# Query weights packed with the preceding chunk's keys and asked for three chunks ahead, in a decoder step with gathered experts

### Which function is being tuned?

```python
xn = rmsnorm(x); z = xn @ W_in
y_conv = conv_module(z)        # GLU, causal depthwise conv of width 31, LayerNorm, swish
y_hgrn = gated_recurrence(z)   # HGRN2, 4 heads
y_fox  = forgetting_attention(z)   # 8 heads x 64
m = sum_b sigmoid(G_b xn) * (y_b @ W_branch[b])
h = x + m @ W_out
# experts: 8 heads, product keys, top 16 of each head, 16384 experts
q = rmsnorm(h) @ wq                      # 1024 -> 16 chunks of 128
s = einsum('thpd,hpnd->thpn', q, keys)   # each chunk with its own 128x128 keys
top, eidx = product_key_top16(s)
hid = einsum('td,thkd->thk', xn2, u[eidx])
y = h + einsum('thk,thkd->td', gelu(hid) * softmax(top), v[eidx])
out = rmsnorm(y)
```

### Which lines change?

The keys of chunk c now travel with the query weights of chunk c + 1 (the last chunk carries its own as well). So the scores of chunk c read the buffer of the next chunk, chunk c is released one chunk earlier, and three chunks instead of two are asked for before the norm; from then on the request stands one chunk further ahead. In groups two and three the first three attention weight chunks are asked for before the other loads of their stage, and the waits that stood there move into `fox_begins`, which several engines call. In the third group the first conv weights are asked for before the two halo loads; the halo loads count on one semaphore, and the first conv now waits for both.

```diff
@@ -847,8 +847,10 @@
                     sp.wait_ge(v_z, after(28 * g + unit.z + 1))
             elif il < 40:
                 sp.wait_ge(o_ps, after(8 * g + il - 31))
+            elif il == 40:
+                sp.wait_ge(q_ps, after(16 * g + 1))
             else:
-                sp.wait_ge(s_ps, after(16 * g + il - 39))
+                sp.wait_ge(s_ps, after(16 * g + (il - 40 if il < 55 else 16)))
 
         def owner(of, il):
             for unit in of.filled:
@@ -864,6 +866,9 @@
             if g:
                 eng.wait_ge(s_ok, after(16 * g))
                 eng.wait_ge(q_ok, after(16 * g))
+                for j in range(3):
+                    eng.wait_ge(xn_stored[j], after(16 * g))
+                eng.wait_ge(h_stored, after(16 * 3 * g))
             if g == 2:
                 eng.wait_ge(row_free, after(summed(last_use[RING + 1] + 1, False)))
                 eng.wait_ge(exp_ok, after(DB))
@@ -887,11 +892,10 @@
                 for dst, src in ((row_coef, "c_rows"), (heads, "c_heads"), (causal, "c_causal")):
                     sp.dma_start(dst[:], io[src]).then_inc(f_consts, 16)
             else:
+                for u in range(3):
+                    yield from weights(sp, BASES[g] + u, io["w_fox"][rows(u), :], KD * P, plan.at(0) - 7)
                 yield plan.at(0) - 6
                 fox_begins(sp, plan)
-                for j in range(3):
-                    sp.wait_ge(xn_stored[j], after(16 * g))
-                sp.wait_ge(h_stored, after(16 * 3 * g))
                 sp.wait_ge(f_stored, after(16 * fox_stores(g, 0)))
                 sp.wait_ge(cs_stored, after(16 * 2))
                 sp.dma_start(cg[:, :], io["cs_scratch"][:, off:end]).then_inc(fc_loaded, 16)
@@ -906,7 +910,7 @@
                             sp.wait_ge(used, after(i))
                             sp.dma_start(w_fox[u][:, :], io["w_fox"][rows(3 * i + u), :]).then_inc(fw_loaded[u], 16)
                 else:
-                    for u in range(3):
+                    for u in range(3 if i else 0):
                         yield from weights(sp, BASES[g] + 3 * i + u, io["w_fox"][rows(3 * i + u), :], KD * P, plan.at(i) - 7)
                     yield plan.at(i) + 5
                     sp.wait_ge(fpv, after(plan.unit(i, 0)))
@@ -1252,6 +1256,11 @@
         def trunk_sp(sp, plan):
             g = plan.g
 
+            def conv_weights(unit):
+                for v in range(2):
+                    yield from weights(sp, chunk_of(plan, unit) + v, io["w_conv"][(2 * unit.n + v) * P:(2 * unit.n + v + 1) * P, :], KD * P, unit.slot - 8)
+
+            yield from conv_weights(plan.one("C", 0))
             if g == 2:
                 for i in range(2):
                     yield plan.start - 2
@@ -1263,8 +1272,8 @@
             for unit in plan.filled:
                 k = chunk_of(plan, unit)
                 if unit.kind == "C":
-                    for v in range(2):
-                        yield from weights(sp, k + v, io["w_conv"][(2 * unit.n + v) * P:(2 * unit.n + v + 1) * P, :], KD * P, unit.slot - 8)
+                    if unit.n:
+                        yield from conv_weights(unit)
                     if g == 2 and unit.n >= 2:
                         yield unit.slot
                         sp.wait_ge(glu_ok, after(4 * g + unit.n))
@@ -1283,7 +1292,8 @@
                 return weights(sp, FIRST[g] + 32 + cc, io["w_outs"][cc * P:(cc + 1) * P, :], 8 * P, due)
 
             def query_weights(c, due):
-                return weights(sp, FIRST[g] + 40 + c, io["w_query"][c * P:(c + 1) * P, :], 9 * P, due)
+                width = 9 * P if c < 15 else 10 * P
+                return weights(sp, FIRST[g] + 40 + c, io["w_query"][c * P:(c + 1) * P, 0:width], width, due)
 
             for cc in range(2):
                 yield from out_weights(cc, plan.out - 8)
@@ -1294,7 +1304,7 @@
                              io["x_all"][t * P:t * P + n, :].rearrange("p (k n) -> p k n", k=KD)).then_inc(x_loaded, 16)
             for cc in range(2, 8):
                 yield from out_weights(cc, plan.out + plan.out_step * (cc - 1))
-            for c in range(2):
+            for c in range(3):
                 yield from query_weights(c, plan.out + plan.out_step * (c + 7))
             yield plan.norm
             sp.wait_ge(res_ok, after(8 * (g + 1)))
@@ -1309,8 +1319,8 @@
                     sp.dma_start(io["xn_scratch"][t * P + half * n:t * P + half * n + n, :].rearrange("p (k n) -> p k n", k=KD),
                                  normed[g][0:n, :, j * P:(j + 1) * P]).then_inc(xn_stored[j], 16)
             for c in range(16):
-                if c + 2 < 16:
-                    yield from query_weights(c + 2, plan.query + plan.query_step * (c + 1))
+                if c + 3 < 16:
+                    yield from query_weights(c + 3, plan.query + plan.query_step * (c + 1))
                 yield plan.query + plan.query_step * c + 10
                 sp.wait_ge(s_ok, after(16 * g + c + 1))
                 first = P if g == 0 else 0
@@ -1404,13 +1414,13 @@
                 last.then_inc(xt_ps, 1)
 
             def scores(c):
-                k = FIRST[g] + 40 + c
+                k, block = (FIRST[g] + 41 + c, KD) if c < 15 else (FIRST[g] + 55, KD + 1)
                 yield plan.query + plan.query_step * c + 6
                 pe.wait_ge(q_ok, after(16 * g + c + 1))
                 if c >= 2:
                     pe.wait_ge(s_ok, after(16 * g + c - 1))
                 for j, t, nj in plan.tiles:
-                    last = pe.matmul(banks[g][2 + c % 2][0:nj, j * P:(j + 1) * P], qT[c % 2][:, j * P:j * P + nj], wst[k % 3][:, KD * P:(KD + 1) * P],
+                    last = pe.matmul(banks[g][2 + c % 2][0:nj, j * P:(j + 1) * P], qT[c % 2][:, j * P:j * P + nj], wst[k % 3][:, block * P:(block + 1) * P],
                                      start=True, stop=True)
                 last.then_inc(s_ps, 1)
 
@@ -1566,7 +1576,7 @@
                 if g < 2:
                     ch(dve.tensor_copy(tails[:, i, :], ext[g][:, full:full + HALO]))
                 else:
-                    dve.wait_ge(halo_loaded, 16 * (i + 1))
+                    dve.wait_ge(halo_loaded, 16 * max(i + 1, 2))
                 if g == 0 and i == 0:
                     dve.wait_ge(consts, after(16 * CONSTS))
                 for j in range(CONV_K):
@@ -2176,8 +2186,9 @@
     out["cache_v"] = a["cache_v"][0].reshape(PHYS * PAGE, 512)
     out["cache_lfT"] = a["cache_logf"][0].transpose(0, 2, 1).reshape(PHYS * 8, PAGE)
     out["page_table"] = a["page_table"].reshape(DB * PAGES)
+    keys = a["peer_keys"][0].reshape(16, P, P).transpose(0, 2, 1)
     out["w_query"] = np.concatenate([a["peer_wq"][0].reshape(KD, P, 16, P).transpose(2, 1, 0, 3).reshape(16 * P, KD * P),
-                                     a["peer_keys"][0].reshape(16, P, P).transpose(0, 2, 1).reshape(16 * P, P)], 1)
+                                     np.roll(keys, 1, 0).reshape(16 * P, P), keys.reshape(16 * P, P)], 1)
     out["peer_uv"] = np.concatenate([a["peer_u"][0], a["peer_v"][0]], 1)
 
     s, t = np.arange(P)[:, None], np.arange(P)[None, :]
```

### What does the profiler show before the change?

How to read it: one execution, slowest core, us unless ns; L and a number is a source line. 1 busy time by engine, 2 the same in 40 slices (tenths; PEclk the granted TensorE clock), 3 DMA queues, 4 the chain that set the end, 5 groups by cost and what they waited for, 6 DMA issues and landing times. The chain is left out here.

```text
span 4469.1 us, 52943 instructions
## 1 busy us (share of the span) xinstructions
PE 3554.8 (80%) x18525; PEld 2679.3 (60%) x18525; DVE 2709.4 (61%) x5686; ACT 2293.3 (51%) x4217; POOL 1423.5 (32%) x1160
## 2 busy tenths in 40 slices
PE   7999799997778998696888777789768566666666
PEld 5666576575666666664555666567756455555554
DVE  3555435316899775634675598698442766756744
ACT  3222111113766464754555477556464676666665
POOL 0000000002334233334444344234331445645553
PEclk9999899998989999897788899999878766666666
DMA  2000222247999899999999999999998999999997
GB/s 81 29 29 29 82 93 73 94 129 269 371 390 385 353 379 350 414 371 375 365 344 399 350 414 408 380 379 418 366 360 287 419 420 421 421 421 421 421 417 316
DMA packets 293636, 1390.04 MB, mean 311 GB/s; under 512 B 35111, under 2 KB 100327, under 8 KB 153093
## 3 DMA queue, kind: packets, MB, share of 16 engines
q0 software_dynamic: 158720, 1143.02, 63.3%
q1 hardware_dynamic: 134669, 243.89, 15.5%
HBM read 1353.22 MB, written 33.95 MB: 310 GB/s over the span
## 5 line engine op out<-in xcount | busy, mean ns | idle before, releaser
L1999 POOL DMA_INDIRECT p_ring<-in_peer_uv,p_idx x806 | 974.9, 1210 | 1369.6 <-PE psum L2018 1250.1
L2096 DVE CUSTOM_DVE_ANT_0 p_ring<-p_ring,p_xn 128x1024 f32<-128x1024 f32 x806 | 980.3, 1219 | 566.4 <-DMA p_ring<-in_peer_uv,p_idx 565.4
L2018 PE MATMUL psum<-ident,p_ring 128*128 128x128 f32 x5944 | 992.1, 323 | 410.8 <-ACT p_ring L2062 410.0
L2018 PEld LDWEIGHTS psum<-ident,p_ring 128*128 128x128 f32 x5944 | 832.2, 168 | 603.4 <-ACT p_ring L2062 520.3
L2062 ACT ACTIVATE p_ring<-p_ring,p_act_w 128x1024 f32<-128x1024 f32 x743 | 853.7, 1149 | 24.3
L2056 ACT ACTIVATE p_gl<-p_hid 128x1 f32<-128x1 f32 x1088 | 217.3, 200 | 1012.5 <-DVE p_hid L2096 1010.3
L1999 POOL DMA_INDIRECT group<-in_peer_uv,p_idx x282 | 371.9, 1319 | 1011.9 <-issue 550.8
L2018 PE MATMUL psum<-ident,group 128*128 128x128 f32 x2112 | 372.9, 336 | 135.8 <-ACT group L2062 135.7
L1349 PE MATMUL psum<-group,t_w 128*128 128x384 f32 (+1 forms) x1344 | 451.1, 480 | 28.6 <-DMA t_w<-in_w_conv 16.3
L2096 DVE CUSTOM_DVE_ANT_0 group<-group,p_xn 128x1024 f32<-128x1024 f32 x282 | 343.3, 1220 | 204.9 <-DMA group<-in_peer_uv,p_idx 202.9
L2018 PEld LDWEIGHTS psum<-ident,group 128*128 128x128 f32 x2112 | 310.9, 175 | 203.9 <-ACT group L2062 182.2
(11 more groups left out here) (332 smaller groups left out, 4476.9 us busy)
## 6 DMA issues: line engine op xcount, KB each, us to landing
t_w<-in_w_merge SPq DMA_DIRECT2D x72, 768.0 KB, 8.2
t_w<-in_w_query SPq DMA_DIRECT2D x48, 576.0 KB, 7.9
group<-in_cache_kT SPq DMA_DIRECT2D x64, 256.0 KB, 7.5
group<-in_cache_v SPq DMA_DIRECT2D x64, 256.0 KB, 3.7
p_ring<-in_peer_uv,p_idx POOLq DMA_INDIRECT x806, 11.6
t_w<-in_w_conv SPq DMA_DIRECT2D x24, 512.0 KB, 7.3
t_w<-in_w_outs SPq DMA_DIRECT2D x24, 512.0 KB, 7.7
t_w<-in_w_fox SPq DMA_DIRECT2D x24, 512.0 KB, 25.4
```

Source lines behind the costliest of these rows:

```text
L1999: pool.indirect_dma_start(row[g], None, io["peer_uv"], bass.IndirectOffsetOnAxis(ap=idx[:, u, c:c + 1], axis=0)).then_inc(row_loaded[g], 16)
L2018: last = pe.matmul(acc[u][:, k * P:(k + 1) * P], row[given[at][0]][:, D + k * P:D + (k + 1) * P], ident[:, :], start=(c == 0 and k % 4 == ...
L2096: dve.tensor_tensor_reduce(out=row[g][:, 0:D], in0=row[g][:, 0:D], in1=xn[:, u, :], scale=1.0, scalar=0.0, op0=ALU.mult, op1=ALU.add, accu ...
```

### What were the times without the change?

| | before |
|---|---|
| time, median of 3 runs | 4466.02 us (4465.64 to 4472.89) |
| profiled execution | 4470.89 us, span 4469.1 us, mean granted TensorE clock 0.846 |
| busy TensorE / VectorE / ScalarE / GpSimd | 80% / 61% / 51% / 32% of the span |
| moved by DMA | 1390.04 MB, mean 311 GB/s |

### What was predicted before the run?

Slots bound the kernel: TensorE's matmuls plus one gathered row free the next gather, so weight waits delay gathers unless transfers saturate. Gains of 28, 7, 12 and 6 us sum to 53, cut to 38 off 4466: 4428 us, range 4402 to 4458.

### What happened to the run time?

The edit saved 1.2% of the run time.

The changed kernel takes 4416.57 us (median, 4412.03 to 4421.57), the kernel before beside it 4469.45 us (4465.64 to 4475.7): a ratio of 0.9884, 95% interval 0.9869 to 0.9899, so 53 us or 1.16% off. The profiled execution took 4421.57 us, span 4419.7 us; the two profiled executions lie 49.3 us apart, a little less than the medians.

The account below looks back on a forecast made before the run.

Parts of the forecast that it names:

- Four us back per pair of chunks (28 us): Third group's query stage: of 20.2 us per pair of chunks, 4 come back, part of the 8.11 us landing; seven pairs.
- Seven us from the first wait: Last group's query stage: the first wait shrinks by about 7 us, as the third chunk is requested before the stores.
- Twelve us from the first two groups: Query stages of the two earlier groups: they hold about 30 of the 77 us of waits; perhaps 12 come back.
- Six us from the leading attention and conv weights: Attention and conv stages: asking for their weights ahead of other loads gives 6 us.
- The discount from 53 to 38 us: Whole kernel: some transfers already run at saturation and landings lengthen as gathers speed up, so 38 of 53 us count.
- the strongest way to the other side: Transfer engines: earlier requests crowd the gathers, landings grow towards 24 us, later rows come later: 4478 us; slower given 0.05.
- the sum without the discount: Whole kernel: the gains from pairs, first wait, two earlier groups and leading weights, 28, 7, 12 and 6, total 53 us.

### Why was the prediction right, and which terms were off?

**The main cause.** The forecast was 4428 us, because each query chunk is asked for one chunk earlier, so that TensorE stops waiting in the query stages and, with it, the gathers that it paces. The kernel went from 4469.45 to 4416.57 us, and the earlier requests are the main cause. With the packing alone, all leading loads undone, it took 4418.66 us; with the leading loads alone 4463.54 us beside 4466.06 for the kernel before. In the third group's query stage the old kernel ran a ring: a chunk is asked for behind the query matmuls of the chunk two before it and the scores and store that follow them, lands 8.1 us later, and only then come its own matmuls, behind which the next request but one stands. Two chunks per turn of 20.2 us is 10.1 us a chunk. With the keys in the next chunk the buffer is free one chunk earlier, three chunks share a turn, and 20.2 / 3 = 6.7 us, an estimate from the old turn, is less than the 7.07 us that TensorE needs for a chunk and its share of gathered rows. So the ring no longer binds and TensorE does: chunks 4 to 15 of that stage land some 3 us or more before their matmuls start, and TensorE is busy in 93.00 of 93 us there.

**Four us back per pair of chunks (28 us): too small, 6.1 per pair.** The pair fell from 20.2 to 14.1 us. A wait of about 3.6 us was removed from each pair, which the forecast had. It left out the second half: behind each such wait TensorE started at the lower of its two clock levels, 1.2 GHz, and 12 records of query matmuls took 5.80 us instead of 3.43. With no wait the clock stays at 1.00 and that 2.4 us comes back as well. Two windows of the kernel before, over the matmuls behind a wait and over those of the next chunk, which had none (length, busy us, granted clock, DMA share, GB/s):

```profile
3321.46:3327.26 5.80, 5.80 (x14) 3.87 (x15) 1.23 (x2) 0.00 (x0) 0.00 (x0) 0.60 0.11 44
3330.83:3334.30 3.47, 3.47 (x15) 2.47 (x15) 0.46 (x1) 2.42 (x6) 0.47 (x1) 1.00 0.99 368
```

The Trainium skill, TensorE: Matmul & The Clock Gate, section "Why this matters for your kernels", advises to leave no long idle gaps between bursts of matmuls, since the clock drops; the trace agrees with 0.60 against 1.00 in these windows and the two durations. In the traces chunks 4 to 15, six pairs and not the seven of the forecast, brought 35.5 us (a lead over the kernel before of 14.4 us at chunk 3, 49.9 at chunk 15).

**Seven us from the first wait: too large, 3.** The lead grew from 11.3 us at the third group's first chunk to 14.4 at chunk 3. The third chunk was on time, but the fourth then stood behind the same stores: it was asked for at 3300.64 us and landed 15.76 us later, and TensorE waited 18.0 us for it where it had waited 18.8 us for the third. The wait had moved on by one chunk.

**Twelve us from the first two groups: about right, 15.** With the packing in the third group alone the kernel took 4433.21 us, with the packing in all three 4418.66; the first of the two also has the leading loads. Of the 77 us of waits, 36 lay in these groups, somewhat more than the 30 of the forecast, and 22.6 are left, all in the second. In the first group the last chunk was the dear one: before, it was asked for 7.3 us after the first gather and landed after 13.1 us, and TensorE started it 12.6 us behind the one before it; now it is asked for 0.7 us after the first gather, lands after 7.2 us, and comes 5.8 us behind the one before it, like all others.

**Six us from the leading attention and conv weights: not seen.** With these leading loads alone the kernel was 2.5 us faster, with an interval that holds zero (ratio 0.9991, 0.9973 to 1.0009). Counted by the gathered rows, which every kernel handles in the same order, the leading conv weights win about 7 us between rows 512 and 576 (218.1 to 218.5 us with them, 222.4 to 228.5 without), but the leading attention weights lose 3 us between rows 0 and 32. Three weight chunks of 512 KB now stand on the sync engine's queue ahead of the bias rows that VectorE needs first. In the changed kernel:

```profile
1058.71 1.40 SPq L834 DMA_DIRECT2D t_w<-in_w_fox  x3
1060.42 0.33 SPq L901 DMA_DIRECT2D group<-cs_scratch  x1
1060.80 1.25 SPq L903 DMA_DIRECT2D group<-kbias_scratch  x2
```

(sync engine's queue: start, us, what), and VectorE's wait there, which is absent in all three kernels without the lead and present in all three with it (3.1 to 3.8 us):

```profile
DVE group L1216 <- DMA group<-kbias_scratch: 3.8, 1, 3.8
```

The first matmul of that attention came 5.9 us earlier, at 1064.6 instead of 1070.5 us, yet VectorE's third gathered row only 0.2 us earlier, where the first had been 3.9 earlier. The rest of what the two should leave, some 4 us, is within what the runs vary.

**The discount from 53 to 38 us: right in one stage, wrong in the one that counts.** It held that some transfers run at saturation already and that landings lengthen as gathers speed up. In the third group's query stage they did not: query loads landed after 7.6 us in the median, where they had taken 8.0, while the stage went from 272 to 374 GB/s and so stayed below the 420 of the tail. In the second group's query stage, at 376 GB/s already, they did. There the median landing went from 9.0 to 16.0 us, by the same window of the two traces, before and then after (busy us by engine, granted clock, DMA share and GB/s; then the query loads issued in it and their median us to landing):

```profile
1866.00:2032.00 166.00, 138.47 (x696) 99.26 (x695) 59.36 (x96) 94.15 (x175) 50.19 (x47) 0.91 0.96 376
t_w<-in_w_query SPq DMA_DIRECT2D x14, 576.0 KB, 9.0
...
1866.00:2032.00 166.00, 143.44 (x748) 103.62 (x747) 61.89 (x101) 99.15 (x187) 52.91 (x50) 0.93 0.99 394
t_w<-in_w_query SPq DMA_DIRECT2D x12, 576.0 KB, 16.0
```

Landings of up to 23.3 us used up the earlier request, and TensorE's wait for query weights there fell only from 27.5 to 22.6 us. That is the strongest way to the other side, requests that crowd the gathers and a time of 4478 us, and in this stage it came about in part; yet the stage still took 165.2 us instead of 174.5.

That the sum without the discount, 53 us, is what was measured is partly luck. The pairs and the first two groups brought some 7.5 and 2.5 us more than forecast, the first wait and the leading loads 4 and 3.5 less; the terms as measured, some from traces and some from runs, add up to about 56.

**What the packing gives beyond the order.** With the old packing, but the third chunk asked for ahead of the norm's stores and each later one ahead of the store of scores instead of behind it, the kernel took 4432.2 us: 34 us off 4466.06 (18 to 41 by the interval), where the packing in all groups took 47 off on the same chip (30 to 66). No run of the one was as fast as the slowest of the other (4426.46 and 4423.43 us). In the third group's query stage the ring of two chunks became some 17 us round and the clock stayed up, but TensorE went on waiting, 12.3 us in ten waits, and chunks came every 8.5 us. The packing takes these waits away, and they are about what it gains beyond the order, 13.5 us.

**Open.** In the trace of the changed kernel the lead of 12.2 us that it has at gathered row 256, in the second group's query stage, is gone at row 416, after the sample attention; with the packing alone 12.9 of 15.6 us stay, with the order alone 7.6 of 16.6, so the leading loads are not needed for such a loss. What decides it wasn't found.

### To carry to other kernels

When buffers are filled from a queue, look for the ring of request, landing, use and release, and divide its time by the chunks under way: as long as that is more than the engine's own time per chunk (here 20.2 / 2 against 7.07 us), the engine waits, and moving one small operand so that a buffer is released one chunk earlier can take the wait away. Look at the order on the queue first, though: requests that stand ahead of stores instead of behind them gave 34 of 47 us here without any new layout. Where the transfer engines are already full, as in the second group's query stage, an earlier request mostly buys a longer landing. And before big loads are moved to the front, see which small load then stands behind them and who waits for it.

### What did the runs show of the hardware that was not expected?

A short wait costs TensorE twice, and it can matter more how waits are spread than how long they are in all. The old packing can run its third query stage in two ways with the same code of that stage: in the trace of the kernel before every second chunk's matmuls take 8.0 us and the stage 171.1 us (first query matmul to the end of the last); in the trace of the leads alone nearly all chunks take 5.5 us and the stage 153.5 us. From the fourth chunk on TensorE waited 21.9 us in six waits in the first and 17.8 us in eleven in the second, 4 us less, but the second stretch was 17.7 us shorter, at a granted clock of 0.98 against 0.84. The runs with the old packing spread over 4445.59 to 4490.14 us in 19 runs of the kernel before, those of the changed kernel over 4412.03 to 4421.57 in four. That these two ways are behind the spread, and that the clock decides which way it goes, is read from two traces, not shown by a run.

A load's time to land went with how full the transfer engines were: a query chunk of the same size landed after 8.1 us in the stage at 272 GB/s and after 23.9 us in a stretch at 418 GB/s (window of the kernel before):

```profile
3302.00:3321.00 19.00, 0.69 (x5) 0.33 (x4) 7.40 (x12) 5.60 (x12) 0.94 (x1) 0.60 1.01 418
```

Part of the long landing may come from the sync engine's own stores ahead of the chunk, the last of which was issued at 3288.16 us and took 31.7 us to land; no run separates the two. The Trainium skill, Trainium Kernel Development and Optimization, section "Key Constraints", says that loads issued from the different engines' queues run on the same 16 DMA engines and interleave; the trace agrees, since from 3297.5 to 3321.4 us, while the chunk was under way, the gathers' queue (the first line) and the queue of the sync engine's transfers shared the 16 engines' time (packets, MB, share):

```profile
q0 software_dynamic: 1102, 7.97, 78.9%
q1 hardware_dynamic: 1430, 1.97, 22.1%
```
